# Every second block of layer 1's up projection as three fp32r products

## The edit

Even blocks of `up1` stay plain float32 products; odd blocks become three fp32r products per slice of parted weights and rows. The rows are kept whole in a tensor of their own (`h_whole`) for the even blocks, filled by GpSimd, and as high and low piece for the odd ones. Four pairs of buffers hold parted weights.

```diff
@@ gemm_stage
-        if net.region is None:
+        if net.region is None or not whole_f32:
             h_hi, h_lo = (sb(f"{name}_h_{x}", [P, KD, T], F32R) for x in ("hi", "lo"))
@@ gemm_stage, GpSimd
                         if exact_h:
+                            pool.wait_ge(hi_s, d + 1)
                             pool.tensor_copy(exact_h[0][:, d, :], hf[d % HF][:, exact_h[1]:exact_h[2]]).then_inc(kept, 1)
@@ trunk
-            gemm_stage(nc, net, "up1", S_EDGED, net.w_up1, **own, norm=(1, 1, edged_ends, False), ffn=(1,), after=(net.w_dn1, FT // 2))
+            h_whole = keep.enter_context(nc.sbuf_tensor("up1_h_whole", [P, KD, EDGED], F32))
+            gemm_stage(nc, net, "up1", S_EDGED, net.w_up1, ring=ring, w_slots=4, exact=lambda b: b % 2 == 0, exact_h=(h_whole, 0, EDGED), norm=(1, 1, edged_ends, False), ffn=(1,), after=(net.w_dn1, FT // 2))
```

## The computation

```python
def conv_ffn(h, w_up, conv_w, conv_b, w_down):
    u = h @ w_up                                   # (T, 1024) @ (1024, 5632)
    T = u.shape[1]
    pad = CONV_W // 2                              # CONV_W = 3
    up = jnp.pad(u, ((0, 0), (pad, pad), (0, 0)))
    u = functools.reduce(jnp.add, [up[:, t:t + T] * conv_w[t] for t in range(CONV_W)]) + conv_b
    gate, val = jnp.split(u, 2, axis=-1)
    return (jax.nn.silu(gate) * val) @ w_down
...
hl = modulate(rmsnorm(xl, g_ffn_pre[i]), m_l[3], m_l[4])
xl = xl + m_l[5] * rmsnorm(conv_ffn(hl, w_up[i], conv_w[i], conv_b[i], w_down[i]), g_ffn_post[i])
```

## Where the time went without the edit

| | |
|---|---|
| time, median of 3 runs (lowest to highest) | 1560.67 us (1558.41 to 1565.43) |
| the profiled execution's own time | 1565.09 us |
| its span, slowest core | 1563.3 us (cores 1549.3 to 1563.3) |
| granted TensorE clock of that core, mean | 0.94 |
| TensorE busy over the span | 1364.6 us (87%) |
| VectorE, ScalarE, GpSimd busy | 794.6, 630.4, 281.1 us |
| `up1`, 1434 to 1512 us: TensorE busy of 78 us | 77.28 us, clock 0.99 |
| the same stretch: VectorE, ScalarE, GpSimd busy | 36.53, 25.32, 0.00 us |
| the same stretch: share of the DMA engines, rate | 0.95, 284 GB/s |
| `down1`, 1512 to 1563 us: TensorE busy of 51 us | 42.04 us, clock 0.92 |

### Profiler output for the unedited kernel

One profiled execution on the slowest core, in us unless ns is written; L12 is line 12 of the kernel. 1 busy time (PEld: TensorE's weight loads), 2 busy tenths in 40 slices (PEclk: granted clock), 3 DMA queues, 4 the chain that ended last, 5 costly groups with the idle time before them and its releaser, 6 DMA issues. The chain is left out here.

```text
span 1563.3 us, 25211 instructions; the slowest of 8 cores (1549.3 to 1563.3 us)
## 1 busy us (share of the span) xinstructions
PE 1364.6 (87%) x9952; PEld 1229.1 (79%) x9952; DVE 794.6 (51%) x1523; ACT 630.4 (40%) x1160; POOL 281.1 (18%) x318
## 2 busy tenths in 40 slices
PE   3799999987897488879789999999998886887997
PEld 1699988876665265579789999999998885667997
DVE  1576643124454855766864545465335743653431
ACT  1565432125555642254553343344443532433320
POOL 0121110013100204122320111012333131410000
PEclk9799999998998699989899999999999998998999
DMA  9797632369856557674342232244456547616994
GB/s 267 245 284 232 211 114 91 114 201 283 263 172 191 169 178 231 185 221 144 123 132 90 78 92 78 89 125 137 147 155 135 149 138 200 170 27 181 293 304 141
DMA packets 113350, 264.91 MB, mean 169 GB/s; under 512 B 11408, under 2 KB 60784, under 8 KB 113104
## 3 DMA queue, kind: packets, MB, share of 16 engines
q1 hardware_dynamic: 85536, 212.59, 45.8%
q10 hardware_dynamic: 22096, 33.53, 7.4%
q0 software_dynamic: 5600, 17.17, 3.3%
HBM read 240.50 MB, written 22.74 MB: 168 GB/s over the span
## 5 line engine op out<-in xcount | busy, mean ns | idle before, releaser
L2954 PE MATMUL body_ps<-body_region,body_w_hi 128*128 128x388 f32 (+1 forms) x2496 | 530.9, 315 | 26.0 <-DVE body_w_lo L3068 17.1
L2954 PEld LDWEIGHTS body_ps<-body_region,body_w_hi 128*128 128x128 f32 x2496 | 411.5, 192 | 29.4 <-issue 13.7
L2954 PE MATMUL body_ps<-body_region,body_w_lo 128*128 128x388 f32 (+1 forms) x1248 | 355.1, 314 | 0.0
L1577 PE MATMUL proj_ps<-proj_area,proj_w_hi 128*128 128x512 f32 (+2 forms) x1040 | 254.3, 344 | 3.6 <-POOL proj_area L1742 3.4
L2954 PEld LDWEIGHTS body_ps<-body_region,body_w_lo 128*128 128x128 f32 x1248 | 224.0, 192 | 0.0
L3068 DVE TENSOR_TENSOR body_w_lo<-body_raw,body_w_hi 128x1024 fp32r<-128x1024 f32 (+1 forms) x132 | 159.8, 1212 | 89.5 <-ACT body_w_hi L2976 89.5
L1577 PEld LDWEIGHTS proj_ps<-proj_area,proj_w_hi 128*128 128x128 f32 x1040 | 182.9, 191 | 23.2 <-issue 3.7
L2976 ACT ACTIVATE body_w_hi<-body_raw 128x1024 fp32r<-128x1024 f32 (+1 forms) x132 | 135.6, 1029 | 85.7 <-PE body_ps L2954 40.9
L1577 PE MATMUL proj_ps<-proj_area,proj_w_lo 128*128 128x512 f32 (+2 forms) x520 | 167.6, 342 | 0.0
L3178 DVE SCALAR_TENSOR_TENSOR body_wide<-body_ps,pcol,body_wide 128x255 f32<-128x255 f32 (+1 forms) x176 | 89.3, 547 | 134.0 <-ACT body_wide L3048 132.8
L3048 ACT ACTIVATE body_wide<-body_ps,pcol 128x388 f32<-128x388 f32 (+1 forms) x88 | 51.4, 616 | 149.9 <-PE body_ps L2954 149.9
(11 more groups left out here) (343 smaller groups left out, 1930.1 us busy)
## 6 DMA issues: line engine op xcount, KB each, us to landing
body_raw<-in_w_up SPq DMA_DIRECT2D x60, 512.0 KB, 4.0
ring<-in_w_up SPq DMA_DIRECT2D x44, 512.0 KB, 5.4
gla_w_mod<-in_w_mod ACTq DMA_DIRECT2D x14, 1536.0 KB, 10.0
proj_w_raw<-in_w_a SPq DMA_DIRECT2D x41, 512.0 KB, 5.0
body_raw<-in_w_dn SPq DMA_DIRECT2D x32, 512.0 KB, 4.1
ring<-in_w_dn SPq DMA_DIRECT2D x16, 704.0 KB, 6.3
na_w_mod<-in_w_mod ACTq DMA_DIRECT2D x7, 1536.0 KB, 11.0
na_bias<-in_na_bias SPq DMA_DIRECT2D x8, 1280.0 KB, 12.3
```

Of the source, the lines that this page charges most:

```text
L1577: m = pe.matmul(ps[t % 3][:, at:at + n], wt[t % CUT_W][:, K * P:(K + 1) * P], h, start=(K == 0 and i == 0), stop=(K == KD - 1 and i == 2))
L2954: m = pe.matmul(at(j, s), wt[n % CUTS][:, w], h[s][:, K, :], start=(opens(t, K) and i == 0), stop=(shuts(t, K) and i == 2))
```

## On the chip

Change in run time: +4.7%.

The change makes the kernel slower: 1633.9 us median of 4 runs (1630.14 to 1648.43) against 1560.32 us (1558.41 to 1565.43), a ratio of 1.0474 with a 95% interval of 1.0429 to 1.0519.

A forecast was written before the change was run, and what follows sets the result against it. The prediction took TensorE to bound up1: pairs of 6.1 us in place of 3.7 made 131 us against 80, plus about 3.5 us at the head, 54 us more. It forecast 1615 us, range 1582 to 1680.

The forecast's parts named there:

- the sum: In up1, 21 x 6.1 + 2.8 = 131 us against 80, plus about 3.5 us at the head: 54 us more.
- TensorE bounds the stage and its loss reaches the end: In up1, 704 TensorE records fill 81.7 us almost without a gap; another stage follows, so any loss reaches the end.
- can't follow faster than the 116 ns of a float32 record: In up1's parted blocks, 24 fp32r records at no less than 116 ns each: 2.8 us in place of 1.86.
- 59 ns by columns and 232 ns: Other prices per narrow fp32r record in up1: 59 ns loses some 24 us, 232 ns some 116 us.
- Evacuation, SiLU, copy and subtraction hold the next parted block back by 3.3 us: Between parted blocks of up1, 0.46, 0.30, 1.03 and 1.21 us plus handovers make 3.3 us; TensorE stands for 1.4.
- A pair takes 6.1 us, 131 us from the first parted block to the last: In up1, a plain and a parted block take about 3.3 + 2.8 = 6.1 us in place of 3.7.
- 3.5 us for parting and copying the rows at the head: At the start of up1, parting and copying the rows costs about 3.5 us.
- Faster would need narrow records at the scaled price and partings that run ahead: Rival for up1: a parted block takes 1.4 to 1.6 us with no wait, total 1555 us; chance of faster 0.04.
- the fp32r products lower the clock by themselves: Rival in the two-blocks-ahead experiment: without waits up1's clock stays near 0.75 and the time is above 1610 us.

## Afterwards

### Why the prediction came right, and what it missed

The prediction was slower, 1615 us with 1582 to 1680; the kernel took 1633.9 us. The direction and the wait held; the loss, forecast as 54 us, was 73.6 us, because the sum counted every block at full clock.

The main cause of the loss is that TensorE waits for parted weights (split into a rounded fp32r piece and a rest), which ScalarE and VectorE make only one block ahead, and that with this wait its granted clock falls to half in every second pair of blocks. With the parting merely moved one block earlier, the same products take 1587.5 us, and about 47 of the 72 us that the stage had grown are gone. Four lengths of the stage (the up projection of layer 1), each on the slowest core of a profile, take the loss apart; the head is its first three blocks:

| kernel | stage, us | step, us |
|---|---|---|
| before | 81.4 | |
| changed, parting two blocks ahead (no wait, clock 1.00 behind the head) | 106.3 | 24.9: three products, and a longer head |
| changed, five more float32 products in each gap (wait, clock 1.00 behind the head) | 135.6 | 29.3: the wait |
| changed (wait, clock 0.76 behind the head) | 153.1 | 17.5: the clock |

With the gaps filled, the stage was thus 54.2 us longer than before, the 54 us that the sum had forecast at full clock; the fall of the clock came on top. Point by point:

- *TensorE bounds the stage and its loss reaches the end.* Right: the stage lost 71.7 us, the kernel 73.6 us.
- *A record (one pass of TensorE over the 130 columns) of a narrow fp32r product can't follow faster than the 116 ns of a float32 record, so a parted block takes 2.8 us.* Right within 4%: at full clock 24 records took 2.71 us, 113 ns each. The prices named beside it, 59 ns by columns and 232 ns, are refuted. That the floor would hold was a guess from the float32 records: in layer 0 pieces of 388 and 256 columns were followed after 0.17 and 0.12 us (the lines below: start, length, records), in proportion to the columns; between 256 and 130 columns the proportion ends. The parted block is thus dearer than the plain one at any order of the parting: a pair takes 4.47 us without waits against 3.58 us before (two blocks of 1.79 us), some 20 us over 22 pairs. The page "TensorE: Matmul & The Clock Gate" of the Trainium skill, section "LDWEIGHTS (loading the stationary operand)", gives a weight load as its columns divided by 1.2, in ns, which is an estimate of 107 ns for 128 columns. The spacing of 113 ns is near it, while the records of the loads last 0.19 us each and overlap; no run here shows that the load sets the pace.

```profile
1002.59 0.28 PE L2954 MATMUL body_ps<-body_region,body_w_hi 128*128 128x256 f32 x1
1002.71 0.46 PE L2954 MATMUL body_ps<-body_region,body_w_lo 128*128 128x388 f32 x2
1003.00 0.34 PE L2954 MATMUL body_ps<-body_region,body_w_hi 128*128 128x388 f32 x1
```

The group of two is a piece of 388 columns and one of 256.

- *Evacuation, SiLU, copy and subtraction hold the next parted block back by 3.3 us.* Right: 3.21 us from the end of one parted block to the start of the next. More buffers didn't matter, the program order did: the same four buffers served the kernel that parts two blocks ahead.
- *A pair takes 6.1 us, 131 us from the first parted block to the last.* This is the step that failed. With the gaps filled a pair took 5.91 us, but in the changed kernel 6.86 us on average (144.1 us for 21 pairs, forecast as 128). The forecast priced the gap and not what the gap does to the clock: pairs with a gap and pairs at half clock alternate. The missing term is 17.5 us on the slowest core.
- *3.5 us for parting and copying the rows at the head.* About right for the rows: the first row operation stands 8.0 us ahead of the second block, against 4.9 us before. But the next two blocks then ran mostly at half clock, 5.18 and 4.58 us against 2.71 and, with the wait, 3.21 us at full clock, for which the sum had no term. With the partings two blocks ahead the longer head accounts for the 5 us or so of stage that the three products don't explain.
- *Faster would need narrow records at the scaled price and partings that run ahead.* The partings ahead were tried and the price is what it is: still 1.6% slower than before (interval 0.8 to 2.3%).

That the fp32r products lower the clock by themselves is refuted: 92.4 us of them and plain blocks without a gap ran at 1.00. Nor did the wait lower it by itself: with plain products in both blocks and the wait kept, the kernel took 1597.8 us, TensorE stood idle for 1.25 us in every 5.07 us, and the clock held at 0.98. In the changed kernel, with the wait and the products together, TensorE stood idle for 1.21 us in a full-clock pair of 5.9 us, and the clock fell. Why it takes both stays open. Nor did it fall alike on all cores: in the same profiled execution the stage took 139 us on one core, at a clock of 0.89, and 153 us on the slowest.

### What to carry to other kernels

Before work is added ahead of TensorE, follow the program order of the engines that do it: here one block of lookahead put four instructions in a row between two blocks, and idle shares of half and more on both engines didn't help. A short wait that recurs can have a second price, a lower granted clock, and then the wait itself shrinks in the profile, since slower blocks hide it: here 13.1 us of wait stood there, where wait and clock together cost 46.8 us of the stage. Read the clock of the stretch beside the wait, and compare the length of blocks that the change didn't touch. Three fp32r products that each load their weights didn't beat one float32 product at 130 columns: 24 records at 113 ns against 16 at about the same.

### What the hardware showed unexpectedly

- Ten records of useless work per pair made a stage 17.5 us shorter, by keeping the granted clock at 1.00 in place of 0.76.
- The clock locked into a cycle of two pairs, 13.66 us, for most of the stage on the slowest core: the 16 records of a plain block filled 2.00 us in one pair and 3.77 us in the next.
- A gap of about 1.2 us cost clock in pairs of 5.9 us with three fp32r products in the second block (0.76), and almost none in pairs of 5.07 us with plain products alone (0.98).
- An fp32r product of 130 columns followed the last one after 113 ns. In layer 0 a piece of 388 columns was followed after 0.17 us and one of 256 columns after 0.12 us: from 388 to 256 columns the price fell in proportion, from 256 to 130 it hardly fell.
